# The first loads reordered, w_in spread over the first pass, and exponentials with VectorE evacuations at the start of an eight-core trunk layer

### What does this kernel compute?

```python
x = x + 0.5 * (silu(n @ w_gate) * (n @ w_up)) @ w_down      # n = rms_norm(x, ffn1_norm); D_FF = 2816
h = rms_norm(x, mix_norm); proj = h @ w_in                  # w_in: 1024 x 2824
y_m = mlstm_mixer(...)        # 4 heads x 128, chunks of 128 rows with a carried state
y_a = swa(...)                # 8 query heads x 64, window 128
x = x + concat(y_m, y_a) @ w_out
x = x + 0.5 * swiglu(rms_norm(x, ffn2_norm), ...)           # as the first line, with weights of its own
```

### Which lines change?

Four things change, all at the start. (1) SyncE's first loads are issued in the order identity, rows 0, gain, rows 1 to 7, sample rows. The load of gate and up weights of j = 1 waits for rows 1, that of j = 2 for rows 3, and the first down weights for rows 6. (2) The nine small constants (`cols`) wait for j = 2 of pass 0, and part k of w_in for j = 4 + 2k of pass 0, all three tiles. (3) In pass 0, j = 0, 1, 2 compute the sigmoid of the gate by Exp, Ln, Exp, as all other passes do, with a product on VectorE more; j from 3 on keep Silu. (4) The transposes of pass 0 are copied out of PSUM by VectorE in place of ScalarE. ScalarE starts once the epsilon constant is set, without waiting for the identity. The planner's lists hold the same dependencies, and so the planned orders are new.

```diff
+def plain(p, j):
+    return p == 0 and j >= FIRST          # FIRST = 3; was: plain = p == 0
...
+        turns = 'ACT' if p else 'DVE'
...
-            put('PE', ('ft', p, i), 0.55, ('DVE', ('fn', p, i)), *old, reader='ACT')
-            put('ACT', ('ft', p, i), 1.05, ('PE', ('ft', p, i)))
+            put('PE', ('ft', p, i), 0.55, ('DVE', ('fn', p, i)), *old, reader=turns)
+            put(turns, ('ft', p, i), 1.05, ('PE', ('ft', p, i)))
...
+    u0 = lambda j: ('PE', ('u', 0, j, 2, [g for g, js in enumerate(GROUPS) if j in js][0]))
+    put('SP', ('ident',), 0.1, lands=3.5)
+    put('DVE', ('start',), 1.0, ('SP', ('ident',)))
     for q in range(8):
-        put('SP', ('xl', q), 0.1, lands=6.0 + 2.0 * q)
+        put('SP', ('xl', q), 0.1, lands=5.0 + 2.5 * q)
         if q == 0:
-            put('SP', ('start',), 0.2)
+            put('SP', ('gain1',), 0.1, lands=7.0)
...
+    put('SP', ('xs',), 0.1, lands=25.0)
+    put('SP', ('cols',), 0.3, u0(2), lands=6.0)
+    for k in range(8):
+        put('SP', ('stage', k), 0.1, u0(4 + 2 * k), ('SP', ('cols',)) if k < 2 else ('ACT', ('fold', k - 2)), lands=10.0)
+        put('ACT', ('fold', k), 2.6, ('SP', ('stage', k)))
...
         def stage(k):
             if k < 8:
+                e.wait_ge(*pe.at('u', 0, 4 + 2 * k, 2))
                 if k >= 2:
                     e.wait_ge(*act.at('fold', k - 2))
                 e.dma_start(out=stg[k % 2], in_=win_d[k * 128:(k + 1) * 128, :]).then_inc(d_stg[k % 2].sem, 16)
...
         def cols():
+            e.wait_ge(*pe.at('u', 0, 2, 2))
...
+                if n in (1, 2):                            # GpSimd, load of gate and up weights
+                    e.wait_ge(*d_x[2 * n - 1].at(1))
...
+                if (p, gi, jl) == (0, 0, 0):               # GpSimd, load of down weights
+                    e.wait_ge(*d_x[6].at(1))
...
-        e.wait_ge(*dve.at('consts'))                       # ScalarE's first wait
+        e.wait_ge(*dve.at('eps'))
...
-                if p == 0:
+                if plain(p, j):
                     e.activation(sg[:, s2, 0:w], ps[:, 0:w], AF.Silu).then_inc(*act.up('sg', p, j, t_))
...
+            elif k == 'ft':                                # VectorE
+                i = it[2]
+                nt = rows(i)
+                e.wait_ge(*pe.at('ftp', 0, i))
+                e.tensor_copy(hTv[:, :, i * 128:i * 128 + nt], ps16(b)[:, :, 0:nt]).then_inc(*dve.up('fhT', 0, i))
```

More of the change, by code:

```diff
@@ L191, in ffn @@
     def ffn(p):
-        plain = p == 0
         order = gu_order(p)
         flat = [x for grp in order for x in grp]
+        turns = 'ACT' if p else 'DVE'
         for i in chunks(p):
@@ L201, in ffn @@
             put('ACT', ('fs', p, i), 1.9, i < 8 and ('SP', ('xl', q)), before, *[i == 8 and f for f in ([('DVE', ('s_xs', 0)), ('DVE', ('s_xs', 1))] if p else [('SP', ('xs',))])])
-            put('DVE', ('fn', p, i), 1.35, ('ACT', ('fs', p, i)), p == 4 and ('SP', ('gain2',)))
+            put('DVE', ('fn', p, i), 1.35, ('ACT', ('fs', p, i)), p == 4 and ('SP', ('gain2',)), p == 0 and ('SP', ('gain1',)))
             if p == 3 and i == 7:
@@ L211, in ffn @@
                 pp, jj = divmod(n - RING, 22)
-                put('POOL', ('wgu', p, j), 0.55, *([('PE', ('u', pp, jj, t, [g for g, js_ in enumerate(GROUPS) if jj in js_][0])) for t in range(len(tiles(pp)))] if n >= RING else []), lands=6.0)
+                put('POOL', ('wgu', p, j), 0.55, *([('PE', ('u', pp, jj, t, [g for g, js_ in enumerate(GROUPS) if jj in js_][0])) for t in range(len(tiles(pp)))] if n >= RING else []), n in (1, 2) and ('SP', ('xl', 2 * n - 1)), lands=6.0 if n else 9.0)
             pg = (p, gi - 1) if gi else (p - 1, 3)
             for jl, j in enumerate(js):
-                put('POOL', ('wd', p, gi, jl), 0.55, *([('PE', ('dn', *pg, i, h)) for i in chunks(pg[0]) for h in range(2)] if pg[0] >= 0 else []), lands=8.0)
+                put('POOL', ('wd', p, gi, jl), 0.55, *([('PE', ('dn', *pg, i, h)) for i in chunks(pg[0]) for h in range(2)] if pg[0] >= 0 else [('SP', ('xl', 6))]), lands=8.0)
             for _, j, t in order[gi]:
@@ L219, in ffn @@
                 done = [('PE', ('dn', *pg, i, 1)) for i in chunks_of(p, t) if i in chunks(pg[0])] if pg[0] >= 0 else []
-                put('PE', ('g', p, j, t, gi), gu_us(p, t), ('POOL', ('wgu', p, j)), *[('ACT', ('ft', p, i)) for i in chunks_of(p, t)], n and ('PE', ('u', *KEY[n - 1])), rank=9, reader='ACT' if plain else 'DVE')
+                put('PE', ('g', p, j, t, gi), gu_us(p, t), ('POOL', ('wgu', p, j)), *[(turns, ('ft', p, i)) for i in chunks_of(p, t)], n and ('PE', ('u', *KEY[n - 1])), rank=9, reader='ACT' if plain(p, j) else 'DVE')
                 old = ('DVE', ('u', *KEY[n - 2])) if n >= 2 else None
                 KEY.append((p, j, t, gi))
-                put('ACT', ('g', p, j, t, gi), 0.6 if plain else 2.0, ('PE', ('g', p, j, t, gi)), old)
-                if not plain:
+                put('ACT', ('g', p, j, t, gi), 0.6 if plain(p, j) else 2.0 if p else 1.4, ('PE', ('g', p, j, t, gi)), old)
+                if not plain(p, j):
                     put('DVE', ('g', p, j, t, gi), 0.8, ('ACT', ('g', p, j, t, gi)))
                 put('PE', ('u', p, j, t, gi), gu_us(p, t), ('PE', ('g', p, j, t, gi)), *done, rank=9, reader='DVE')
-                put('DVE', ('u', p, j, t, gi), 0.75, ('PE', ('u', p, j, t, gi)), ('ACT' if plain else 'DVE', ('g', p, j, t, gi)))
+                put('DVE', ('u', p, j, t, gi), 0.75, ('PE', ('u', p, j, t, gi)), ('ACT' if plain(p, j) else 'DVE', ('g', p, j, t, gi)))
             for i in chunks(p):
@@ L414, in plan @@
     SEQ, KEY = {}, []
-    put('DVE', ('start',), 1.0)
+    u0 = lambda j: ('PE', ('u', 0, j, 2, [g for g, js in enumerate(GROUPS) if j in js][0]))
+    put('SP', ('ident',), 0.1, lands=3.5)
+    put('DVE', ('start',), 1.0, ('SP', ('ident',)))
     for q in range(8):
-        put('SP', ('xl', q), 0.1, lands=6.0 + 2.0 * q)
+        put('SP', ('xl', q), 0.1, lands=5.0 + 2.5 * q)
         if q == 0:
-            put('SP', ('start',), 0.2)
-    for name in (('xs',), ('cols',)):
-        put('SP', name, 0.2, ('SP', ('xl', 0)), lands=22.0)
+            put('SP', ('gain1',), 0.1, lands=7.0)
[4 more added lines that the diff above has]
+        put('ACT', ('fold', k), 2.6, ('SP', ('stage', k)))
     for q in (8, 9):
         put('SP', ('xl', q), 0.1, ('SP', ('stage', 1)), lands=10.0)
[L424 to L427, removed]
+    put('POOL', ('masks',), 1.5, ('POOL', ('wgu', 0, 8)))
     for p in range(6):
@@ L652, in stage @@
                 e.dma_start(out=wst[fc % 3], in_=wout_d[fc * 128:(fc + 1) * 128, :]).then_inc(d_wst[fc % 3].sem, 16)
-        def start():
-            e.dma_start(out=gain[:, :], in_=n1_d.to_broadcast([128, D])).then_inc(d_gain.sem, 16)
-            e.dma_start(out=identf[:, :], in_=ident_d).then_inc(d_const.sem, 16)
         def cols():
+            e.wait_ge(*pe.at('u', 0, 2, 2))
             for to, of in ((amask, amask_d), (esel, esel_d)):
@@ L670, in _ @@
             k = it[0]
-            if k == 'start':
-                start()
+            if k == 'ident':
+                e.dma_start(out=identf[:, :], in_=ident_d).then_inc(d_const.sem, 16)
+            elif k == 'gain1':
+                e.dma_start(out=gain[:, :], in_=n1_d.to_broadcast([128, D])).then_inc(d_gain.sem, 16)
             elif k == 'cols':
@@ L845, in _ @@
                 e.wait_ge(*dve.at('fhn', p, i))
-                take(b, act, 'fhT', p, i)
+                take(b, act if p else dve, 'fhT', p, i)
                 for dc in range(8):
@@ L855, in _ @@
                     for i in chunks_of(p, t_):
-                        e.wait_ge(*act.at('fhT', p, i))
-                take(b, *((act, 'sg') if p == 0 else (dve, 'tg')), p, j, t_)
+                        e.wait_ge(*(act if p else dve).at('fhT', p, i))
+                take(b, *((act, 'sg') if plain(p, j) else (dve, 'tg')), p, j, t_)
                 e.wait_ge(*d_wgu[n % RING].at(n // RING + 1))
@@ L1485, in start @@
         def start():
-            e.memset(epsb[:, :], EPS)
+            e.memset(epsb[:, :], EPS).then_inc(*dve.up('eps'))
             e.memset(onesb[:, :], 1.0)
```

### What did one profiled run look like?

The page is one execution under the profiler, slowest core; times in us unless marked ns, Lnnn a source line. Parts: engine busy times, 40 slices in busy tenths (PEclk is TensorE's granted clock), DMA queues, the critical chain, the costliest instruction groups (busy, mean ns, idle before and its releaser), DMA issues.

```text
span 2067.3 us, 43987 instructions; the slowest of 8 cores (2052.0 to 2067.3 us)
## 1 busy us (share of the span) xinstructions
PE 1946.6 (94%) x11961; PEld 1023.3 (49%) x11961; DVE 1209.6 (59%) x2864; ACT 1025.2 (50%) x2072; POOL 141.4 (7%) x271
## 2 busy tenths in 40 slices
PE   3799999999988999979999999989999999989998
PEld 2465555443344444435455555444555554446554
DVE  2333347888956754446766667456767666454444
ACT  5531157333247553347576565466675655445432
POOL 0011100001000001100000000000000000001110
PEclk9899999999989999999999999999999999999999
DMA  8574466346658444465432321462422324546442
GB/s 224 150 158 72 72 179 161 52 96 138 122 149 245 92 73 78 76 167 119 88 68 52 79 56 39 107 171 54 101 55 53 64 50 80 162 85 93 72 72 93
DMA packets 85759, 212.83 MB, mean 103 GB/s; under 512 B 9076, under 2 KB 30872, under 8 KB 84472
## 3 DMA queue, kind: packets, MB, share of 16 engines
q0 software_dynamic: 38448, 103.99, 31.0%
q1 hardware_dynamic: 47080, 106.03, 15.5%
HBM read 275.64 MB, written 40.41 MB: 153 GB/s over the span
## 4 chain that ended last, share of the span: by engine, by line
PE 78%; DMA 6%; DVE 6%; ACT 5%; issue 3%; SPq 0%; DVEq 0%; ACTq 0%; POOLq 0%
PE ps L881 21%; PE ps L860 19%; PE ps L868 18%; PE ps L828 7%; PE ps L1064 3%; DMA sb_xr<-xb 2%; DMA sb_wgu<-wgu 1%; PE ps L834 1%; DMA sb_xr<-xa 1%; DMA sb_xr<-x 1%; PE ps L949 1%; ACT sb_hn L1197 1%; PE ps L901 1%; PE ps L1030 1%; DVE sb_sg L1483 1%
## 5 line engine op out<-in xcount | busy, mean ns | idle before, releaser
L860 PE MATMUL ps<-sb_hT,sb_wgu 128*128 128x512 bf16 (+2 forms) x2464 | 519.6, 355 | 34.6 <-DMA sb_wgu<-wgu 15.1
L868 PE MATMUL ps<-sb_hT,sb_wgu 128*128 128x512 bf16 (+2 forms) x2464 | 517.2, 353 | 3.1 <-ACT sb_hT L1206 2.0
L881 PE MATMUL ps<-sb_wd,sb_actb 128*128 128x512 bf16 (+1 forms) x2200 | 500.7, 381 | 15.1 <-DVE sb_actb L1483 10.2
L860 PEld LDWEIGHTS ps<-sb_hT,sb_wgu 128*128 128x128 bf16 x2464 | 238.0, 99 | 251.5 <-issue 52.1
L1217 ACT ACTIVATE sb_sg<-ps 128x512 f32<-128x512 f32 (+2 forms) x242 | 135.2, 559 | 441.0 <-PE ps L860 342.7
L868 PEld LDWEIGHTS ps<-sb_hT,sb_wgu 128*128 128x128 bf16 x2464 | 239.0, 99 | 211.1 <-issue 9.4
L881 PEld LDWEIGHTS ps<-sb_wd,sb_actb 128*128 128x128 bf16 (+1 forms) x2200 | 208.7, 98 | 266.5 <-issue 35.7
L1527 DVE SCALAR_TENSOR_TENSOR sb_xr<-ps,sb_xr 128x512 f32<-128x512 f32 x384 | 258.3, 688 | 115.8 <-PE ps L881 112.6
L1483 DVE TENSOR_TENSOR sb_actb<-sb_sg,ps 128x512 bf16<-128x512 f32 (+2 forms) x308 | 188.7, 613 | 174.1 <-PE ps L868 136.9
L1483 DVE TENSOR_TENSOR sb_sg<-sb_sg,ps 128x512 f32<-128x512 f32 (+2 forms) x242 | 154.5, 638 | 226.1 <-ACT sb_sg L1221 218.5
L828 PE MATMUL ps<-sb_win,sb_mix 128*128 128x512 bf16 (+1 forms) x904 | 199.4, 367 | 1.9 <-DVE sb_mix L1705 0.8
(11 more groups left out here) (271 smaller groups left out, 1765.3 us busy)
## 6 DMA issues: line engine op xcount, KB each, us to landing
sb_wgu<-wgu POOLq DMA_DIRECT2D x132, 512.0 KB, 6.0
sb_wd<-wd POOLq DMA_DIRECT2D x132, 256.0 KB, 5.7
x<-sb_xr SPq DMA_DIRECT2D x32, 512.0 KB, 3.5
sb_xm<-x SPq DMA_DIRECT2D x32, 512.0 KB, 5.6
sb_mix<-win SPq DMA_DIRECT2D x8, 1426.0 KB, 11.5
sb_xr<-xa SPq DMA_DIRECT2D x16, 512.0 KB, 15.5
sb_xr<-xb SPq DMA_DIRECT2D x16, 512.0 KB, 10.6
x<-sb_xm SPq DMA_DIRECT2D x16, 512.0 KB, 2.9
```

The costliest lines, as they stand in the source:

```text
L860: m = e.matmul(ps[:, 0:w], wgu[:, n % RING, 0, dc, :], hTv[:, dc, t0:t0 + w], start=dc == 0, stop=dc == 7)
L868: m = e.matmul(ps[:, 0:w], wgu[:, n % RING, 1, dc, :], hTv[:, dc, t0:t0 + w], start=dc == 0, stop=dc == 7)
L881: m = e.matmul(ps[0:nt, :], actv[:, jl, i * 128:i * 128 + nt], wdv[:, jl, half * 512:(half + 1) * 512], start=jl == 0, stop=jl == nj - 1)
```

### How fast was the old version?

| | us |
|---|---|
| median of 3 runs (2071.19 to 2192.74) | 2071.26 |
| the profiled execution's own time | 2069.04 |
| its span on the slowest core, core 1 | 2067.3 |
| TensorE busy, share of that span | 1946.6, 94% |
| VectorE busy | 1209.6, 59% |
| ScalarE busy | 1025.2, 50% |

### Faster or slower?

The edit hardly moved the run time (-0.4%).

The changed kernel takes 2063.67 us (median of five executions) against 2071.26: a ratio of 0.996, 95% interval 0.9945 to 0.9974. It is faster, by 7.6 us where 26 were forecast, and the time lies outside the predicted range.

A forecast was written before the change was run, and what follows sets the result against it. TensorE was taken to bound the kernel nearly everywhere except the first 100 us, with some 46 us idle. Savings there of 10, about 9 and 7 us, together 26, made 2071 into 2045 us, range 2034 to 2060.

The forecast's parts named there:

- the keeping: From 100 to 300 us, TensorE busy for 198.7 of 200: whatever the start gains should reach the end almost whole.
- The start: First 100 us, TensorE idle for some 46: three losses there, together 26 us to be saved.
- the end of the table loads and copies on ScalarE: From 29 to 67 us: without table loads and 1 us copies, TensorE's waits for transposed and normalized rows shrink by about 9.
- the fourth block of weights: Issued at 66.8 us into a queue with w_in's parts, wait 10.9; alone in the queue about 4, so 7 us saved.
- the first term: First gate matmul, at 29.4 us: with only what is needed in flight, expected near 19, 10 us saved.
- They should fit, with a wait or two on weights: w_in's parts, moved into a stretch whose DMA share is 0.56, should fit with a wait or two on weights.
- The other side: Each of w_in's eight parts delays weights, TensorE waiting 10.9 us each: 87 less 26, so 2132; slower by over 2%: chance 0.03.
- The rival: The way to a slower kernel: w_in's eight parts each delay a block of weights, 2132 us; slower by over 2%: chance 0.03.

### Why was the prediction wrong?

The prediction was 2045 us: 26 us saved in the first 100, kept to the end because TensorE is busy for 198.7 of the 200 us that follow. Measured were 2063.67, 7.6 us less than before (9.0 by the mean times 2061.6 and 2070.6). The saving is there; the keeping failed. Below, the lead is how much earlier than the kernel before a kernel reaches a point, as the mean of the eight cores.

- **The start: right in its sum.** When j = 4 of pass 0 ends, the changed kernel's lead is 25.1 us. The three terms were a first gate matmul 10 us sooner, 9 us from the end of the table loads and copies on ScalarE, and 7 us from the fourth block of weights. With the new order of the loads alone (Silu and ScalarE's copies put back) the lead was 5.2 us after j = 0, so the first term was half of what I gave it: the gain and the second chunk of rows still land at 14 and 16 us, and the first gate matmul starts 4.6 us sooner by the mean of the cores, at 25.0 on the slowest core and not at 19. The exponentials and VectorE's copies were worth 11.4 us. From the end of j = 0 to that of j = 4, where the wait for the fourth block fell from 10.9 us (core 1) to 2.4 (core 7), the lead grew by 8.5 (16.6 to 25.1). The errors cancel, so that the sum came out is luck.
- **What a table load cost.** The Trainium skill, page "ScalarE: Activation LUTs", section "What ACT_TABLE_LOAD costs", gives about 2.66 us for each switch of set, a load of 1283 ns and a drain of 1380. The trace agrees with the load, 1.28 us, and not with the sum: before the change one began at 42.19, 0.08 us after the instruction ahead of it had ended, and the next instruction ran at 43.49, 1.30 later. The measurement decides here. The changed kernel has 2 loads in the first 100 us in place of 12.
- **The step that failed: "They should fit, with a wait or two on weights".** The change moves the eight parts of w_in out of the start into the rest of pass 0. I read the room for them from a mean DMA share of 0.56 and put their cost at nothing in the sum. That holds for most parts: from j = 4 to j = 18, with six parts on the way, only 2.9 us of lead are lost. It fails at the end, in two places where a mean says nothing. First, the last part, part 7, is released by the same matmul as the weights of j = 21, which have 4.6 us until they are needed and took 10.7 to land (core 0), where they took 6.5 with the parts' bytes cut to an eighth. With that cut the loss of lead from j = 18 to j = 19 falls from 6.9 to 1.6 us. Second, I did not ask what waits behind the last part. 22 small loads of the sample group need the space that its scaling frees; before the change they were issued at 117 us, and now they fill SyncE's queue for 9 us (core 0) just when the first rows must be stored, to make room for pass 1's rows and for the mixer to read. That store went out 4.1 to 8.1 us late by core, where it was 0.1 us before the change (core 0). With these loads moved behind the row loads of pass 1 the loss from j = 19 to pass 1 falls from 6.8 to 1.2 us, and the kernel takes 2051.26 us.
- **The main cause.** The late end of w_in's loading gave the gain back, through these two collisions: between j = 18 and pass 1 the lead falls by 13.7 us, and with both taken away (by leaving out bytes of w_in and moving the sample loads) by 3.4. That kernel takes 2043.61 us, with the engines' orders unchanged but for SyncE's; by mean times it is 18.3 us below the changed kernel. The two weigh about the same: 6.9 and 6.8 us of the lead, and 11.4 us of the mean time come back with the parts cut alone and 11.2 with the sample loads moved alone. Their sum, 22.6, is more than 18.3, so in part they overlap. That 2043.61 lies 1.4 us from the forecast is luck in part: the lead is 19.8 us at pass 1, and grows by another 9.6 later, which no step of the prediction has.
- **Beside weights on the DMA engines.** The prediction has weights and parts of w_in in one queue; the weights come through GpSimd's and the parts through SyncE's, and still they collide. The Trainium skill, page "DMA: Bandwidth & Descriptors", section "Queues, rings and completion order", says that each DMA engine takes turns between the queue rows that have work. No run here shows the turns themselves. The trace agrees in what it shows: of two loads issued 0.4 us apart in two queues, part 7 landed 9.2 us after its issue, and the weights, of about a third of its bytes, 10.7 us after theirs, where they took 6.5 with the part cut to an eighth; whether the part was slowed too is not shown.
- **The other side.** As the strongest way to a slower kernel I had each of the eight parts delay weights by 10.9 us, 2132 us in all. One part for every second j did not; one for each j lost 19.9 us up to j = 13, at a DMA share of 0.99, with 2059.5 us in all. The rival was a question of spacing.
- **The slowest core.** The mean span of the cores fell by 15.8 us (2059.9 to 2044.1, one profile of each kernel), the slowest core's by 8.3. In that profile the core that has the least lead at pass 1, 1.7 us where the mean kept 8.5, sets the time. In two other executions that took about as long it was another core, so it is not a property of one core; why the cores differ stays open. A mean over cores, or one profile of one of them, would have told the wrong gain.
- **What stays open.** From the first j of pass 1 to the end the lead grows again, by 8.0 us in the changed kernel and by 4 to 11 in its variants. The planned orders differ there from those of before. A wait of 6.1 us for the sample's cached keys, which the kernel before has on its slowest core, is at most 0.9 in the changed one; with the parts loaded early it is there (5.9) and the lead grows by 4.4 only. But with one part for each j it is there too (2.4 to 7.5 by core), and the lead grows by 8.3, so this wait does not explain the growth alone. No run isolates it. Nor does a run move part 7 with all its bytes: what a complete kernel would win back there is not shown.

### What carries over to other kernels?

When a load is moved later, list what is released after it lands (here a buffer, and 22 small loads that were put into the same queue ahead of the row stores) and what is released with it, and compare the time from release to need of each neighbour; a mean DMA share answers neither. Space late loads so that none shares its release with the load that has the shortest time to its need (advice drawn from the loss; no run tried it), and keep small, patient loads out of a queue whose next entry is urgent. A time line of one recurring event (here the issue of each weight block) shows where time is won and lost.

### What did the runs show of the hardware that was not expected?

- The 22 small loads of at most 32 KB took SyncE 9.3 us to issue on core 0 (244.77 to 247.46 + 6.63 = 254.09), 0.42 us each, where part 7 of w_in, 1426 KB, took 0.33: here the number of loads counted and not their bytes.
- After a wait of 6.2 us TensorE's next sixteen matmuls took 4.8 us in place of 2.7, at a mean granted clock of 0.54: the wait cost 2.1 us more than its length.
- With a part of w_in for every second weight block the DMA share from 80 to 130 us was 0.88 (core 0), and the lead up to j = 18 was within 0.7 us of that with an eighth of the bytes; with one for each block the share was 0.99, and TensorE did a fifth fewer matmuls in these 50 us (247 in place of 306).
